# Weights ahead of the input, and GpSimd adding the squares of the first norm

## The diff under test

The transfer of the first half chunk is issued first, then the first gains, the input, the second half and chunk 1. ScalarE and VectorE split the first half chunk before they touch the input, and chunk 1 is also split in halves. TensorE starts with the products of the first pair; the sum of squares is no longer eight products with ones but one, issued in the third pair ahead of its third step. The squares of tiles 4 to 7 go from VectorE to GpSimd, which also adds all eight together. ScalarE makes its four squares after chunk 1, then splits chunks 2 and 3, then takes the root. VectorE splits chunks 2 and 3 and makes the first two diagonals before it takes the reciprocal. Other edits are counts of semaphores that follow from this.

```diff
@@ -35,6 +35,8 @@
 HIGH_MOE = 6
 UNPICK = 128 + 16
 LOOK = 3
+IN_HALVES = 2
+FIRST_SQUARES = KD // 2
 
 
 TURNS = 4
...
@@ -555,12 +557,13 @@
 
 
             half = CH * WIDE // 2
+            sp.dma_start(slot(0)[:, 0:half], w_stream[0][:, 0:half]).then_inc(S["first_landed"], 16)
+            sp.dma_start(vec[:, 0:KD], vec_in[:, 0:KD]).then_inc(S["h_landed"], 16)
             sp.dma_start(h[:, :, :], h_in).then_inc(S["h_landed"], 16)
-            sp.dma_start(vec[:, 0:KD], vec_in[:, 0:KD]).then_inc(S["h_landed"], 16)
-            sp.dma_start(slot(0)[:, 0:half], w_stream[0][:, 0:half]).then_inc(S["first_landed"], 16)
             sp.dma_start(slot(0)[:, half:], w_stream[0][:, half:]).then_inc(dense_landed[0], 16)
+            sp.dma_start(slot(1), w_stream[1]).then_inc(dense_landed[1], 16)
             sp.dma_start(vec[:, KD:], vec_in[:, KD:]).then_inc(S["vec_landed"], 16)
-            for c in range(1, RING):
+            for c in range(2, RING):
                 sp.dma_start(slot(c), w_stream[c]).then_inc(dense_landed[c], 16)
             def shift(j):
 
...
@@ -657,8 +660,8 @@
                         pe.wait_ge(S["moe_low"], items[0] * MOE_CH + (c - C_POST + 1))
                     else:
                         pe.wait_ge(S["weights_low"], lows_made(NTH[c]) + 1)
-                elif b == CH // 2:
-                    pe.wait_ge(S["weights_low"], 2)
+                elif b % CH == CH // 2 and c < IN_HALVES:
+                    pe.wait_ge(S["weights_low"], lows_made(NTH[c]) + 2)
                 return *parts_at(c, b % CH, b % CH + 1), first
 
             def begun(first, mm):
...
@@ -738,11 +741,14 @@
                 for _ in range(n):
                     pe.matmul(ps[:, bank, 0:2 * P], ones[:, 0:P], ones[:, :], start=True, stop=True)
 
-            keep_busy(6, 6)
-            pe.wait_ge(S["sq_ready"], KD)
-            for k in range(KD):
-                mm = pe.matmul(ps[:, 7, 0:T0], ones[:, 0:P], hn[:, k, :], start=(k == 0), stop=(k == KD - 1))
-            mm.then_inc(S["sum_done"], 1)
+            keep_busy(9, 6)
+
+            def sum_first(k):
+
+                if k == 2:
+                    pe.wait_ge(S["sq_summed"], SUMMED.index(0) + 1)
+                    pe.matmul(ps[:, 7, 0:T0], ones[:, 0:P], hn[:, 0, :], start=True, stop=True)\
+                      .then_inc(S["sum_done"], 1)
 
             def conv_tile(j):
                 pe.wait_ge(S["shift_landed"], 16 * TURNS * (j + 1))
...
@@ -766,7 +772,7 @@
             for j in range(8):
                 b = 2 * (j % 3)
                 split_pair(BOFF["pw1"] + j * KD, KD, sq_r, in_low0, T0, b, S["pair_done"],
-                           after_split("pw1") if j == 0 else None)
+                           after_split("pw1") if j == 0 else sum_first if j == 2 else None)
                 bank_owner[b] = bank_owner[b + 1] = (S["glu_scaled"], j + 1)
                 if j == 0:
                     pe.wait_ge(S["consts_ready"], 2)
...
@@ -1527,18 +1533,21 @@
 
             act.wait_ge(S["consts_ready"], 1)
             act.activation(warm, eps_col, ACT.Sqrt)
+            act.wait_ge(S["first_landed"], 16)
+            split_first(0, 0)
             act.wait_ge(S["h_landed"], 32)
+            for k in range(KD):
+                if k == KD // 2:
+                    wait_landed(act, 0, None)
+                    split_first(0, 1)
+                act.activation(sq_r[:, k, :], h[:, k, :], ACT.Copy, scale=vcol("mix_g0", k)).then_inc(S["input_high"], 1)
+            wait_landed(act, 1, None)
+            split_first(1, 0)
+            split_first(1, 1)
             for k in range(KD // 2):
                 act.activation(hn[:, k, :], h[:, k, :], ACT.Square).then_inc(S["sq_ready"], 1)
-            for k in range(KD):
-                if k == KD // 2:
-                    act.wait_ge(S["first_landed"], 16)
-                    split_first(0)
-                act.activation(sq_r[:, k, :], h[:, k, :], ACT.Copy, scale=vcol("mix_g0", k)).then_inc(S["input_high"], 1)
+            split_weights(3)
             root(1, T0, eps_col)
-            wait_landed(act, 0, None)
-            split_first(1)
-            split_weights(1)
             act.wait_ge(S["vec_landed"], 16)
             act.wait_ge(S["consts_ready"], 2)
             for j in range(8):
...
@@ -1978,16 +1987,15 @@
                        .then_inc(S["normed"], 1)
 
             step(dve.memset(conv_u[:, :, 0:CONVW - 1], 0.0))
+            split_first(0, 0)
             dve.wait_ge(S["h_landed"], 32)
-            for k in range(KD // 2, KD):
-                dve.tensor_tensor(hn[:, k, :], h[:, k, :], h[:, k, :], ALU.mult).then_inc(S["sq_ready"], 1)
             for k in range(KD):
                 if k == KD // 2:
-                    split_first(0)
+                    split_first(0, 1)
                 input_low(h, k, vcol("mix_g0", 0, 8), T0, sq_r, in_low0)
-            split_first(1)
-            inverse_root(0, T0)
-            split_weights(1)
+            split_first(1, 0)
+            split_first(1, 1)
+            split_weights(3)
 
             dve.wait_ge(S["vec_landed"], 16)
             dve.wait_ge(S["consts_ready"], 2)
...
@@ -2002,6 +2010,10 @@
                 dve.tensor_tensor(diag[:, j % 3, :, :], diagonal.unsqueeze(1).broadcast_to([P, n, 32]),
                                   vcol("w_dw", j * n, n).unsqueeze(2).broadcast_to([P, n, 32]), ALU.mult)\
                    .then_inc(S["diag_ready"], 1)
+
+            make_diag(0)
+            make_diag(1)
+            inverse_root(0, T0)
 
             def last_taps(j):
                 dve.wait_ge(S["glu_done"], j + 1)
...
@@ -2031,14 +2043,13 @@
                 dve.wait_ge(S["pair_done"], 2 * j + 2)
                 dve.tensor_tensor(gu[:, j % 2, :, :], ps[:, 2 * (j % 3):2 * (j % 3) + 2, 0:T0], times_root(T0), ALU.mult)\
                    .then_inc(S["glu_scaled"], 1)
-                if j == 0:
-                    split_weights(2)
                 dve.wait_ge(S["glu_sig"], j + 1)
                 dve.scalar_tensor_tensor(out=conv_u[:, j, CONVW - 1:CONVW - 1 + T0], in0=gu[:, j % 2, 0, :],
                                          scalar=vcol("b_pw1", j), in1=gu[:, j % 2, 1, :],
                                          op0=ALU.add, op1=ALU.mult).then_inc(S["glu_done"], 1)
                 last_taps(j)
-                make_diag(j)
+                if j >= 2:
+                    make_diag(j)
                 split_weights((BOFF["pw1"] + j * KD + KD - 1) // CH + LOOK)
                 if j >= 2:
                     take_conv(j - 2)
...
@@ -2673,8 +2684,20 @@
             pool.memset(ones[:, :], 1.0).then_inc(S["consts_ready"], 1)
             pool.wait_ge(S["consts_ready"], 1)
             step(pool.memset(ident[:, :], 0.0))
-            step(pool.affine_select(out=ident[:, :], in_=ident[:, :], compare_op=ALU.not_equal, fill=1.0,
-                                    base=0, pattern=[[-1, P]], channel_multiplier=1))
+            pool.affine_select(out=ident[:, :], in_=ident[:, :], compare_op=ALU.not_equal, fill=1.0,
+                               base=0, pattern=[[-1, P]], channel_multiplier=1).then_inc(S["consts_ready"], 1)
+            pool.wait_ge(S["consts_ready"], 2)
+            pool.wait_ge(S["h_landed"], 32)
+            for k in range(KD // 2, KD):
+                step(pool.tensor_tensor(hn[:, k, :], h[:, k, :], h[:, k, :], ALU.mult))
+            for k in range(KD // 2 + 1, KD):
+                step(pool.tensor_tensor(hn[:, KD // 2, :], hn[:, KD // 2, :], hn[:, k, :], ALU.add))
+            for k in range(KD // 2):
+                pool.wait_ge(S["sq_ready"], k + 1)
+                ins = pool.tensor_tensor(hn[:, 0, :], hn[:, 0, :], hn[:, k or KD // 2, :], ALU.add)
+                if k < KD // 2 - 1:
+                    step(ins)
+            ins.then_inc(S["sq_summed"], 1)
             step(pool.affine_select(out=tri[:, :], in_=ones[:, 0:P], compare_op=ALU.is_ge, fill=0.0,
                                     base=0, pattern=[[-1, P]], channel_multiplier=1))
             step(pool.memset(sel[:, :, :], 0.0))
```

More of the change, by code:

```diff
@@ L127 @@
 PLAIN_NORMS = [1, 3, 4, 5, 7]
-SUMMED = [2, 3, 4, 5, 6, 9]
+SUMMED = [0, 2, 3, 4, 5, 6, 9]
 PAIRS2 = 24
@@ L182, in highs_made @@
 def highs_made(n):
-    return n + sum(c in HALVED for c in SPLIT_CHUNKS[0:n]) + (n > 0)
+    return n + sum(c in HALVED for c in SPLIT_CHUNKS[0:n]) + min(n, IN_HALVES)
 def lows_made(n):
-    return n + (n > 0)
+    return n + min(n, IN_HALVES)
 def half_due(s, behind):
@@ L546, in sq_at @@
         def sq_at(i, k):
-            return S["sq_ready"], 8 * i + k + 1
+            return S["sq_ready"], FIRST_SQUARES + 8 * (i - 1) + k + 1
         @block.sync
@@ L894, in route @@
                     mm.then_inc(S["router_done"], 1)
-            pe.wait_ge(S["consts_ready"], 3)
+            pe.wait_ge(S["consts_ready"], 4)
             pe.wait_ge(S["bands_ready"], 2)
@@ L1064, in compress_beside @@
                 block_of(c * CH)
```

(22 more changed lines are left out.)

## The computation

```python
h = jnp.concatenate([meta, x], axis=1)              # 272 x 1024
hn = rms_norm(h, mix_norm_g[0])                     # h * rsqrt(mean(h*h) + eps) * g
u = hn @ w_pw1 + b_pw1                              # 1024 -> 2048
a, gate = jnp.split(u, 2, axis=-1)
u = a * jax.nn.sigmoid(gate)
u = lax.conv_general_dilated(u, w_dw, ...)          # depthwise, 31 taps
u = jax.nn.silu(layer_norm(u, ln_g, ln_b))
h = h + u @ w_pw2 + b_pw2
...                                                 # feed-forward, pooling, experts, two more layers
```

## Baseline

| | |
|---|---|
| median of 3 runs | 2000.71 us (1991.76 to 2001.9) |
| span of the profiled execution | 1990.6 us |
| PE busy | 1956.3 us (98%) |
| DVE busy | 1529.7 us (77%) |
| ACT busy | 1214.8 us (61%) |
| POOL busy | 63.2 us (3%) |
| 0 to 5 us | PE busy 3.54, DVE 0.28, ACT 1.50, POOL 3.45 us |
| 5 to 10 us | PE busy 3.09, DVE 3.64, ACT 3.81, POOL 3.79 us |
| 10 to 15 us | PE busy 5.00, DVE 2.93, ACT 3.15, POOL 4.54 us |
| 15 to 20 us | PE busy 4.78, DVE 4.82, ACT 5.00, POOL 3.00 us |
| 20 to 25 us | PE busy 4.39, DVE 4.93, ACT 4.13, POOL 0 us |
| 50 to 80 us | PE busy 30.00, DVE 27.83, ACT 7.28, POOL 0 us |

### Its profile

How to read it: one execution, slowest core, us unless ns; L and a number is a source line. 1 busy time by engine, 2 the same in 40 slices (tenths; PEclk the granted TensorE clock), 3 DMA queues, 4 the chain that set the end, 5 groups by cost and what they waited for, 6 DMA issues and landing times.

```text
span 1990.6 us, 31567 instructions
## 1 busy us (share of the span) xinstructions
PE 1956.3 (98%) x12160; PEld 1717.4 (86%) x12160; DVE 1529.7 (77%) x1652; ACT 1214.8 (61%) x1297; POOL 63.2 (3%) x105
## 2 busy tenths in 40 slices
PE   9899999999999999999999999999999999999998
PEld 8699998788888888888888888879988899999997
DVE  7875654889998999999998989996477467776652
ACT  4264443777778787787877777774354456545433
POOL 2020000000000000000000000001000100030000
PEclk9999999999999999999999999999999999999999
DMA  7544553499999999999999999994532334444542
GB/s 267 165 144 174 172 201 115 153 365 374 352 371 363 365 375 356 371 363 365 371 358 371 364 365 364 363 352 149 190 129 94 139 107 149 169 174 186 186 175 95
DMA packets 75831, 510.76 MB, mean 257 GB/s; under 512 B 8544, under 2 KB 13664, under 8 KB 14688
## 3 DMA queue, kind: packets, MB, share of 16 engines
q1 hardware_dynamic: 75744, 509.50, 68.7%
HBM read 507.18 MB, written 2.29 MB: 256 GB/s over the span
## 4 chain that ended last, share of the span: by engine, by line
PE 84%; DVE 7%; issue 3%; ACT 3%; DMA 2%; POOL 1%; ACTq 0%; SPq 0%; DVEq 0%; POOLq 0%
PE ps L990 9%; PE ps L994 9%; PE ps L993 9%; PE ps L684 8%; PE ps L687 8%; PE ps L688 8%; PE ps L1015 4%; PE ps L1019 4%; PE ps L1018 4%; PE ps L1290 2%; PE ps L1293 2%; PE ps L1292 2%; DMA ring<-w_stream 1%; PE ps L1216 1%; DVE ring_r L1936 1%
## 5 line engine op out<-in xcount | busy, mean ns | idle before, releaser
L2076 DVE TENSOR_TENSOR ring_r<-ring,high 128x2048 fp32r<-128x2048 f32 x227 | 517.7, 2289 | 55.0 <-ACT high L1685 34.5
L1685 ACT ACTIVATE high<-ring 128x2048 fp32r<-128x2048 f32 x224 | 428.5, 1914 | 15.9 <-DMA ring<-w_stream 14.8
L1936 DVE TENSOR_TENSOR ring_r<-ring,high 128x2048 fp32r<-128x2048 f32 x125 | 286.6, 2297 | 119.8 <-ACT high L1480 119.5
L993 PE MATMUL ps<-ring_r,big_r 128*128 128x512 f32 x896 | 349.1, 390 | 0.0
L687 PE MATMUL ps<-scr_r,high 128*128 128x256 f32 (+1 forms) x1200 | 341.9, 285 | 0.0
L1480 ACT ACTIVATE high<-ring 128x2048 fp32r<-128x2048 f32 x125 | 237.5, 1907 | 149.4 <-PE ps L684 51.1
L2076 DVE TENSOR_TENSOR ring_r<-ring,scr_r 128x2048 fp32r<-128x2048 f32 x112 | 256.4, 2289 | 38.3 <-ACT scr_r L1685 37.8
L684 PE MATMUL ps<-sq_r,high 128*128 128x272 f32 (+1 forms) x832 | 237.5, 285 | 0.8 <-DVE ring_r L1936 0.8
L688 PE MATMUL ps<-sq_r,ring_r 128*128 128x272 f32 (+1 forms) x832 | 237.1, 285 | 0.0
L687 PEld LDWEIGHTS ps<-scr_r,high 128*128 128x128 f32 x1200 | 226.3, 189 | 0.2
L1685 ACT ACTIVATE scr_r<-ring 128x2048 fp32r<-128x2048 f32 x112 | 214.4, 1915 | 17.2 <-DMA ring<-w_stream 17.2
(11 more groups left out here) (522 smaller groups left out, 3825.1 us busy)
## 6 DMA issues: line engine op xcount, KB each, us to landing
ring<-w_stream SPq DMA_DIRECT2D x476, 1024.0 KB, 4.8
big<-spread SPq DMA_DIRECT2D x32, 146.0 KB, 3.1
spread<-big SPq DMA_DIRECT2D x8, 151.0 KB, 5.7
h<-h_in SPq DMA_DIRECT2D x1, 1088.0 KB, 5.0
ring<-w_stream SPq DMA_DIRECT2D x2, 512.0 KB, 6.9
out<-hn SPq DMA_DIRECT2D x4, 256.0 KB, 2.2
vec<-vec_in SPq DMA_DIRECT2D x1, 572.0 KB, 8.0
h<-gain_in SPq DMA_DIRECT2D x1, 512.0 KB, 5.5
```

The source lines that it names most:

```text
L993: pe.matmul(o, x_item_high[:, k, :], w_low[:, cols], start=False, stop=False)
L1685: act.activation(w_high, w, ACT.Copy).then_inc(S["moe_high"], 1)
L1936: dve.tensor_tensor(w_low, blocks_at(c, 0, CH), w_high.bitcast(F32), ALU.subtract).then_inc(S["weights_low"], 1)
L2076: dve.tensor_tensor(w_low, w, w_high.bitcast(F32), ALU.subtract).then_inc(S["moe_low"], 1)
```

## A guess before measuring

The prediction took TensorE's work as unchanged and VectorE as pacing the first 107 us; the first scaled pair at 25.9 us against 26.5 allowed gained 0.6 us of 2000. It forecast 1999.5 us, range 1990 to 2004 us.

## On the chip

About level: a run takes 0.5% more time than it did.

The changed kernel takes 2006.68 us, the median of five executions from 1997.14 to 2011.21 us. The kernel before, timed beside it, takes 1993.48 us (1991.76 to 2001.9). The ratio is 1.005 with a 95% interval of 1.0028 to 1.0072: it became slower, by about half a per cent. The profiled execution has a span of 2004.9 us against 1990.6 us before, 14.3 us more.

The account below looks back on a forecast made before the run.

Parts of the forecast that it names:

- a first stage that ends 0.6 us earlier: First stage: the first scaled pair may come as late as 26.5 us without loss and comes at 25.9, gaining 0.6 us.
- That only the first 107 us can move: Whole run: nearly all is TensorE work that the change leaves alone; only the first 107 us can move.
- That VectorE sets the pace of the first stage: First 107 us: from 20.77 us, the first scaled pair, the chain of waits runs through VectorE nearly without a gap.
- TensorE's earlier first product: Start of the first stage: first product near 8.3 us instead of 13.27, but VectorE was not waiting for it.
- The input at 7.4 us: Start of the kernel: with half the first weights transferred ahead, the input lands about 1.2 us later, at 7.4 us.
- VectorE's operations at their old lengths: VectorE before the first scaled pair: low parts of chunks 2 and 3 at 2.20 us each, two diagonals at 0.96 each.
- ScalarE done with chunk 3 at 19.2 us: ScalarE from 7.4 us: inputs, half chunks and squares until 15.4 us, then chunks 2 and 3 at about 1.9 us each.
- The scaled pair at 25.9 us: VectorE ends chunk 3 at 21.6, block sums and diagonals at 24.0, the reciprocal ahead of the pair at 25.9 us.
- The relief of 5.7 us for the rounds behind: First two rounds: 6.3 us shorter by work moved ahead, less 0.6 us of a sigmoid wait the chunk had covered.
- GpSimd done at 18 to 19.5 us: GpSimd in the first stage: eleven operations at 0.9 to 1.1 us end then, before the third pair asks.
- The rival as put: First stage: GpSimd's additions double beside VectorE, root 5 us late, about 2005 us; no own chance, within 0.5% had 0.91.

## Looking back

### Why the prediction was wrong

The prediction was no change, 1999.5 us within 1990 to 2004 us, from a first stage that ends 0.6 us earlier (taken from the median of 2000.71 us this gives 2000.1 us, and no step leads to the other 0.6 us). The kernel came out 0.5% slower (2006.68 against 1993.48 us, ratio 1.005), and the first stage ends 5.8 us later.

The main cause has two parts. The lasting one: the first scaled pair comes at 30.54 us in place of 20.77 us, 9.8 us later, and the work moved ahead of it relieves the rounds behind it by only 3.9 us. The 5.8 us that are left stand at the stage's end (first product of the second convolution weights at 112.5 against 106.7 us) and at the beginning of the pooling (346.4 against 340.6 us). The other part is TensorE's clock, which the prediction put at nothing: in the profiled execution it was 0.50 from 353 to 370 us, and 6.9 us were lost there. Of the 14.3 us between the two profiled executions 5.8 us come from the first stage and 8.5 us arise behind 346 us.

Step by step:

- That only the first 107 us can move: the edits act only there, but 8.5 of the 14.3 us arose later, most of them by the clock. That VectorE sets the pace of the first stage, and that TensorE's earlier first product (10.27 in place of 13.27 us) is worth nothing: held as far as the eighth scaled pair, with the root close behind VectorE (below). Behind that pair the transfers for the last convolution tiles decide: with GpSimd's squares and additions left out the eighth pair came 2.0 us earlier and the stage's end 0.8 us.
- The input at 7.4 us: it was 9.09 us (before 6.19 us). This step failed by 1.7 us. ScalarE now splits the half chunk ahead of the input and so needs both. With the input transferred first again it waited for the half chunk until 8.11 us and began on the input at 9.07 us.
- VectorE's operations at their old lengths: this step failed. While GpSimd multiplied and added, four low parts took 2.89 and 3.79 us in place of 1.94 and 1.79; with GpSimd's work left out they took 1.74 us, and the first scaled pair came 2.06 us earlier, at 28.48 us. With the input transferred first again GpSimd had an idle stretch, and in it a low part took 0.49 us, around it 1.00 us. The profile of before held a small warning: one of GpSimd's many 128x8 operations took 1.36 us where its like took 0.31, and it stood beside VectorE's half chunk at 15.14 us.

```profile
15.12 1.36 POOL L2713 TENSOR_SCALAR vec<-vec 128x8 f32<-128x8 f32 x1
16.76 0.31 POOL L2713 TENSOR_SCALAR vec<-vec 128x8 f32<-128x8 f32 x1
```

- The Trainium skill has the rule on its page "SBUF — State Buffer", section "Who interferes with whom": a VectorE instruction with two inputs in SBUF contends with a GpSimd instruction that reads SBUF, not with one that only writes it. The traces agree with that rule: the low parts, with two inputs, took 0.87 to 1.01 us in place of 0.50 us beside GpSimd's work, and the half chunks 1.78 to 1.79 us in place of 1.22 us. The reciprocal, with one input, kept its 1.84 to 1.85 us, but GpSimd was then writing for part of the time, so that this is a weak sign.
- ScalarE done with chunk 3 at 19.2 us: it was 21.56 us, 2.4 us later. The later input took 1.7 us of this and two waits of 0.52 and 0.57 us for chunks that had not landed, which the sum took as there, 1.1 us; ScalarE's own operations came out 0.4 us shorter than put. In the changed kernel this was hidden, as VectorE, slowed, never waited for ScalarE behind 9.72 us. Without GpSimd's work it holds the pair, as VectorE then waits 2.19 us for chunk 2.
- The scaled pair at 25.9 us: it was 30.54 us, 4.6 us later. Without GpSimd's work it was 28.48 us: 2.4 us by ScalarE's later chunks and 0.27 us of waiting for the root. GpSimd's work adds the other 2.06 us.
- The relief of 5.7 us for the rounds behind: it was 13.97 us from the first to the third scaled pair against 17.91 us before, 3.9 us. The term missed is the table load. VectorE waited 1.96 us for the first sigmoid, not 0.6. In the changed program the load itself waits for the scaled pair and begins at 31.37 us; before, the waits for constants and vectors stood on an earlier chunk and the load ran at 20.53 us. It takes 1.28 us, and the 1.4 us that VectorE waits longer are most of the 1.8 us missed. The Trainium skill, page "ScalarE: Activation LUTs", section "What ACT_TABLE_LOAD costs", gives about 1283 ns for the load; the trace agrees with 1.28 us. That the load moved back up would return this time is read from the traces and wasn't run.
- GpSimd done at 18 to 19.5 us, before the third pair asks: it was 20.36 us, and the product with ones came at 27.47 us, so GpSimd was in time as forecast. But the root, which the sum had ready at 24.0 us, ended at 28.62 us, and it ties with VectorE's last diagonal (28.54 us). The sum's place in the third pair is the next limit: VectorE waited for the root for 0.27 us without GpSimd's work and for 1.51 us with the input transferred first again. No run placed the sum earlier.
- The rival as put, GpSimd's additions at twice their length beside a busy VectorE and about 2005 us from it: two of the seven additions took 1.62 us, the other five 0.84 to 0.86 us, and GpSimd was still in time. The contention was there, but it was VectorE's slowing that cost time. That 2005 us lies near the measured 2006.68 us is chance, as about half of the difference was the clock.

Without the fall of the clock the number would have looked right: the one execution of the changed kernel with a mean clock of 0.996 took 1997.14 us, inside the range, with the stage's sum wrong by 6.4 us all the same (0.6 us earlier forecast, 5.8 us later measured). That would have been luck. In the other four executions the mean clock was 0.990 or 0.991 and the time 2005 to 2011 us. A mean clock of 0.993 or less was seen in 5 of 32 executions of the kernel before, in 3 of 9 of the same kernel started later, and in 4 of 31 of the three variants of the changed kernel, where the one with the input transferred first again, which has nearly the same timeline, had it in one of 10. What stays open: whether the changed kernel is truly hit oftener, or whether four of five was chance or the chip of that session, on which two of the five executions of before took 2001 us too.

The lasting loss is 4 to 6 us, or 0.2 to 0.3%, not the 13 us between the medians. With the input transferred first again the delay was 5.8 us until 346 us and 4.5 us at 1605 us; the median was 6.3 us above that of before over executions with a mean clock of 0.994 or more, and 3.6 us above it over those at 0.996 (four against 13).

Not settled by a run either is what makes most of the 5.8 us. With GpSimd's work left out the stage's end came only 0.8 us earlier. With that and the transfers put back, 3.0 us of the delay remained at the third scaled pair, and the traces leave for it ScalarE's order (half chunk ahead of the input), the two chunks ahead of the pair, and the table load.

### What to carry to other kernels

Starting the first product earlier gained nothing here, as another engine paced the stage: follow the pacing engine's last operation ahead of its first round, and count what must have landed before its first one. Before work goes to an idle GpSimd, look at what VectorE does at that time: if its instructions there have two inputs in SBUF, the help can cost VectorE time (here 6.7 us in place of 3.5 for eight operations). When waits are moved or dropped in a program, look which instruction carries the ones behind them; a table load that was hidden can end up behind the very result that it should have been ready for.

### What the runs showed of the hardware

VectorE's operations with two inputs in SBUF took 1.5 to 2 times as long beside GpSimd's products and additions on 128x272 tiles (0.87 to 1.01 us in place of 0.50, 1.78 in place of 1.22), two of GpSimd's additions took 1.62 us in place of 0.85 beside VectorE's half chunks, while ScalarE's four high inputs took the same time as before to 0.02 us. The granted clock can fall to 0.50 for 17 us or more in a stretch of short products with gaps, in some executions and not in others of kernels with the same products there at the same times, and this is worth 6.9 us of the time: with effects of a few microseconds, executions have to be compared at like clocks. Even small differences of it count: the medians of the kernel before were 1994.26 us at a mean clock of 0.996 (13 executions) and 1990.23 us at 0.998 (six).
